# Four modulation pieces instead of seven in the first group, three in the recurrent output projection, and six orders of work

### What does this kernel compute?

```python
# first block: layer 0 is recurrent (HGRN2), layer 1 is forgetting attention (FoX)
shift, scale, gate = split(silu(c) @ mod_w[l] + mod_b[l], 3)      # modulation of layer l, c is one row of 1024
h = rms(x, norm_g[l]) * (1 + scale) + shift
# layer 0: q, f, i, g = split(h @ a_w_in, 4), each 2048 wide
#   logf = log(lb + (1 - lb) * sigmoid(f)); k = (1 - lb) * sigmoid(-f); chunks of 64 tokens, 16 heads of 128
#   o = causal (q*exp(b)) @ (k*exp(-b)).T @ i + state term;  y = (rms(o) * silu(g)) @ a_w_out
# layer 1: shift_kv, scale_kv = split(silu(c) @ kv_mod_w + kv_mod_b, 2)
#   k, v, forget = split(rms(x) * (1 + scale_kv) + shift_kv) @ kv_w;  q, g = split(h @ b_w_in, 2)
#   p = softmax(q @ k.T + F_t - F_s, causal);  y = ((p @ v) * silu(g)) @ b_w_out
x = x + gate * y
# second block, two layers, each: x = x + mixer(rms(x)); x = x + swiglu(rms(x), w1, w3, w2)
# even mixer: sparse attention (8 heads of 64, top 64 keys by an index score) beside a pooled mix of four windows,
#   concatenate([attention, pooled]) @ w_out
# odd mixer: stick-breaking attention, 16 heads of 64
```

### What does the change do?

Three modulation pieces leave the first group of the first projection (they stood after pieces 1 to 7, and now stand after 1, 3, 5 and 7). The list stays in order, so every later piece in the projection carries a modulation piece of a later place in the list, and the last three pieces stand after pieces 1, 3 and 5 of the output projection. The four pieces among the key pieces move among the value pieces. Six orders change with it: the start (a small identity of its own for the transpose of c, the vector rows issued by ScalarE, x asked for earlier, the first norm ahead of a modulation column); the order of state and score mask in the recurrence; the late splits of the forgetting softmax; the sparse selection, in which the second query norm moves into the middle; the split of the pooled rows, from VectorE to GpSimd; and ScalarE's last split in the stick-breaking attention.

```diff
@@ -55,13 +55,16 @@
-        if (1 <= n < 8 or n in (16, 18, 19, 21, 22, 23) or n >= 24) and mods:
+        if n in (1, 3, 5, 7, 16, 18, 19, 21, 22, 23) or 24 <= n < 31:
             pieces.append(("mod", *mods.pop(0)))
-    pieces += [("a_out", n) for n in range(8)]
+    for n in range(8):
+        pieces.append(("a_out", n))
+        if n in (1, 3, 5):
+            pieces.append(("mod", *mods.pop(0)))
     mods = [(m, q) for m in (14, 15) for q in range(2)]
...
         pieces.append(("kv", n))
-        if 1 <= n <= 4:
+        if n in (8, 10, 12, 14):
             pieces.append(("mod", *mods.pop(0)))
@@ -217,6 +220,10 @@
+        def mod_bank(m):
+
+            return ps[:, m % 2 if m in (12, 13) else 6 + m % 2, :]
+
         def square_bank(n):
@@ -238,6 +245,7 @@
         silu_c_ready = sem("silu_c_ready")
+        eps_written = sem("eps_written")
         unit_ready = sem("unit_ready")
@@ -530,6 +538,7 @@
         c_row = work[0:KD, 2 * P:3 * P]
+        c_ident = work[0:KD, 3 * P:3 * P + KD]
         ROWS_A = sum(n for _, n in VEC_A)
@@ -633,6 +642,14 @@
                 pool.tensor_tensor(mixed[:, g, :], mixed[:, g, :], u[:, PAD:], ALU.subtract).then_inc(st("ev_mixed"), 1)
+            for pair in range(2):
+                wait_read(pool, "ev_pool", pair)
+                c = slice(OUT2 + 4 + 2 * pair, OUT2 + 6 + 2 * pair)
+                full = pooled[:, 2 * pair:2 * pair + 2, :]
+                pool.tensor_copy(act_hi[:, c, :], full).then_inc(st("ev_pool_hi"), 1)
+                pool.wait_ge(st("ev_pool_hi"), pair + 1)
+                pool.tensor_tensor(act_lo[:, c, :], full, act_hi[:, c, :].bitcast(F32), ALU.subtract)\
+                    .then_inc(st("ev_pooled"), 1)
             for c in range(HE // 2):
@@ -874,7 +891,7 @@
                     pe.wait_ge(mod_read, m - 1)
-                bank = ps[:, 6 + m % 2, :]
+                bank = mod_bank(m)
                 pe.wait_ge(mod_summed, 2 * (m + 1))
@@ -885,16 +902,16 @@
-            pe.wait_ge(c_in, 16)
+            pe.wait_ge(c_in, 32)
+            pe.transpose(ps[:, 5, 0:KD], c_row, c_ident).then_inc(c_turned, 1)
             pe.wait_ge(ident_in, 16)
-            pe.transpose(ps[:, 5, 0:KD], c_row, ident[0:KD, 0:KD]).then_inc(c_turned, 1)
             pe.wait_ge(rows_a_in, 16 * len(VEC_A))
...
             mod_columns(1)
+            norm(0)
             mod_columns(2)
-            norm(0)
             mod_columns(3)
@@ -970,7 +987,7 @@
             pe.wait_ge(unit_free["v"], before("v", unit[0] - 1))
-            pe.wait_ge(mod_read, 14)
+            pe.wait_ge(mod_read, 12)
             for i in range(HA + 3):
@@ -991,8 +1008,11 @@
                 out_half("a_out", k, False, False)
+                if k in (6, 12):
+                    mod_columns(12 if k == 6 else 13)
             pe.wait_ge(st("ot_split"), HA)
             out_last("a_out", (HA - 3, HA - 2, HA - 1), THREE)
+            pe.wait_ge(mod_read, 14)
@@ -1021,10 +1041,11 @@
                     head_square_sums(ones_r, n - 1)
-                for m in mod_end.get(("kv", n), ()):
-                    mod_columns(m)
             for n in range(4):
                 project_tokens("v", "kv", KV, (lambda: head_square_sums(ones_r, 7)) if n == 0 else None)
+                for piece in (8 + 2 * n, 9 + 2 * n):
+                    for m in mod_end.get(("kv", piece), ()):
+                        mod_columns(m)
             bank = open_unit("forget")
@@ -1359,6 +1380,7 @@
             sp.dma_start(c_row, a["c"].rearrange("a (r c) -> (a r) c", c=P)).then_inc(c_in, 16)
+            sp.dma_start(c_ident, const[0:KD, 0:KD]).then_inc(c_in, 16)
             for n in range(len(PIECES)):
@@ -1366,8 +1388,6 @@
                 if n == 2:
-                    vector_rows(sp, VEC_A, vec_rows[0], rows_a_in)
-                if n == 3:
                     sp.dma_start(x[:, :, :], a["x"][0].rearrange("(t p) n -> p t n", p=P)).then_inc(x_in, 16)
@@ -1451,6 +1471,8 @@
             act.activation(silu_c, ps[:, 5, 0:KD], ACT.Silu).then_inc(silu_c_ready, 1)
+            vector_rows(act, VEC_A, vec_rows[0], rows_a_in)
+            act.wait_ge(eps_written, 1)
             norm(0, SELF, scale0, shift0)
@@ -1754,7 +1776,7 @@
                     take_queries(1 + p // 2)
-                advance(last_v + NSPLIT + 2 * p - 1)
+                advance(last_v + NSPLIT + 2 * p - (p < HO // 2))
                 if p >= 1:
@@ -1793,7 +1815,7 @@
                             mod_sum(piece[1], piece[2])
-                            if piece[2] == 1 and piece[1] not in (4, 14):
+                            if piece[2] == 1 and piece[1] not in (4, 12, 14):
                                 mod_take(piece[1] - 1)
@@ -1904,7 +1926,7 @@
-            dve.memset(eps_t, EPS)
+            dve.memset(eps_t, EPS).then_inc(eps_written, 1)
             dve.wait_ge(silu_c_ready, 1)
@@ -1912,10 +1934,10 @@
             for m in range(1, 4):
-                if m == 3:
+                mod_sum(m, 0)
+                if m == 2:
                     rstd_diagonal(0, 0)
                     rstd_diagonal(0, 1)
-                mod_sum(m, 0)
                 mod_sum(m, 1)
@@ -1979,7 +2001,7 @@
             advance(last_ag + NSPLIT - 1)
-            mod_take(13)
+            mod_take(11)
             dve.wait_ge(unit_free["a"], before("a", FIRST["a_g"] + 7))
@@ -2006,13 +2028,6 @@
                     advance(last_ag + NSPLIT + i - HA - 2)
-                if i < HA:
-                    dve.wait_ge(st("att_ready"), i + 1)
-                    if i >= 2:
-                        dve.wait_ge(st("o_ready"), i - 1)
-                    dve.copy_predicated(att_sb[:, i % 2, :, :], att_mask[:, :, :],
-                                        ps[:, 4 + i % 2, 0:T].rearrange("p (t c) -> p t c", t=2))\
-                        .then_inc(st("att_masked"), 1)
                 if 1 <= i < HA + 1:
@@ -2026,15 +2041,23 @@
                     ins.then_inc(st("state_saved"), 1)
+                if i < HA:
+                    dve.wait_ge(st("att_ready"), i + 1)
+                    if i >= 2:
+                        dve.wait_ge(st("o_ready"), i - 1)
+                    dve.copy_predicated(att_sb[:, i % 2, :, :], att_mask[:, :, :],
+                                        ps[:, 4 + i % 2, 0:T].rearrange("p (t c) -> p t c", t=2))\
+                        .then_inc(st("att_masked"), 1)
             advance(first_half[AT[("kv", 0)]] - 1)
+            mod_take(13)
             add_y(0, True, first_half[AT[("kv", 0)]])
...
-            def normed(stage, i, n, dst, gain):
-
-                bank = unit_of(stage, i)
+            def normed(stage, i, n, dst, gain, ahead=True):
+
+                bank = unit_of(stage, i) if ahead else unit_bank(FIRST[stage] + i)
@@ -2117,7 +2140,7 @@
                         .then_inc(st("fx_max"), 1)
-                if i < HA + 5:
+                if i < HA:
                     advance(last_g + NSPLIT - 1 + i)
@@ -2136,6 +2159,8 @@
                     ins.then_inc(st("fx_prob"), 1)
+                if HA <= i < HA + 5:
+                    advance(last_g + NSPLIT - 1 + i)
             advance(first_half[AT[("ev_qi", 0)]] - 1)
@@ -2158,7 +2183,7 @@
-            def choose(q, n, splits):
+            def choose(q, n, splits, meanwhile=None):
@@ -2171,6 +2196,8 @@
                     advance(splits[TOPK // 8])
+                if meanwhile is not None:
+                    meanwhile()
                 dve.tensor_scalar(sel_eq[:, 0:n], score[:, q], least, None, ALU.is_equal)
@@ -2182,15 +2209,6 @@
                 link(dve.tensor_tensor(ev_bias_t[:, q], sel_gt[:, 0:n], causal[:, q], ALU.add))
-
-            def split_pooled(pair):
-                wait_read(dve, "ev_pool", pair)
-                c = slice(OUT2 + 4 + 2 * pair, OUT2 + 6 + 2 * pair)
-                full = pooled[:, 2 * pair:2 * pair + 2, :]
-                dve.tensor_copy(act_hi[:, c, :], full).then_inc(st("ev_pool_hi"), 1)
-                dve.wait_ge(st("ev_pool_hi"), pair + 1)
-                dve.tensor_tensor(act_lo[:, c, :], full, act_hi[:, c, :].bitcast(F32), ALU.subtract)\
-                    .then_inc(st("ev_pooled"), 1)
@@ -2217,13 +2235,12 @@
             normed("ev_q0", 0, 16, evq[:, 0:2, :], ev_q_gain)
-            choose(Q0, P, {1: last_i + 10, 4: last_i + 11})
-            normed("ev_q1", 0, 17, evq[:, 2:4, :], ev_q_gain)
-            normed("ev_k", 0, 18, evk, ev_gain[:, 1:2])
+            choose(Q0, P, {1: last_i + 10, 4: last_i + 11},
+                   lambda: normed("ev_q1", 0, 17, evq[:, 2:4, :], ev_q_gain, False))
+            normed("ev_k", 0, 18, evk, ev_gain[:, 1:2], False)
             first_out = first_half[AT[("ev_out", 0)]]
-            split_pooled(0)
+            advance(first_out + 1)
             ds_maxima(0)
-            split_pooled(1)
             advance(first_out + 2)
@@ -2290,6 +2307,8 @@
                     dve.tensor_copy(o_full[HD2:P, c % 2, :], sb_bank(2 * c + 1)[HD2:P, 0:T]).then_inc(st("sb_out"), 1)
```

(2 more changed lines are left out.)

### What does the profiler show before the change?

How to read it: one execution, slowest core, us unless ns; L and a number is a source line. 1 busy time by engine, 2 the same in 40 slices (tenths; PEclk the granted TensorE clock), 3 DMA queues, 4 the chain that set the end, 5 groups by cost and what they waited for, 6 DMA issues and landing times.

```text
span 1233.2 us, 19137 instructions
## 1 busy us (share of the span) xinstructions
PE 1165.0 (94%) x7413; PEld 1044.4 (85%) x7413; DVE 828.6 (67%) x1340; ACT 662.8 (54%) x1096; POOL 163.1 (13%) x192
## 2 busy tenths in 40 slices
PE   2899999999989999999999889999999998999998
PEld 2887899998789899998789578888888986888887
DVE  6888998766577454566559757666664665666664
ACT  2447733465466554675455664455564666544452
POOL 0200000055015000243105000000000452000000
PEclk9999999999989999999999999999999999999999
DMA  9996679902557556433443336556545333565552
GB/s 324 298 290 226 218 266 293 344 7 81 161 187 239 173 179 198 137 104 103 154 137 113 129 115 198 193 179 203 179 163 171 103 115 122 174 205 183 192 179 95
DMA packets 154266, 219.82 MB, mean 178 GB/s; under 512 B 5884, under 2 KB 114848, under 8 KB 154176
## 3 DMA queue, kind: packets, MB, share of 16 engines
q1 hardware_dynamic: 153072, 216.43, 54.1%
q0 software_dynamic: 1104, 2.16, 0.5%
HBM read 217.53 MB, written 1.05 MB: 177 GB/s over the span
## 4 chain that ended last, share of the span: by engine, by line
PE 72%; DVE 13%; DMA 8%; ACT 5%; issue 2%; POOL 1%; SPq 0%; DVEq 0%; ACTq 0%; POOLq 0%
PE ps L737 12%; PE ps L741 6%; PE ps L725 6%; PE ps L729 5%; PE ps L726 5%; PE ps L803 5%; PE ps L804 5%; PE ps L808 5%; DMA raw_weights<-in_a_w_in 5%; DVE w_lo L1799 4%; DVE acc L1883 3%; PE ps L774 2%; PE ps L776 2%; PE ps L782 2%; ACT w_hi L1395 2%
## 5 line engine op out<-in xcount | busy, mean ns | idle before, releaser
L1799 DVE TENSOR_TENSOR w_lo<-raw_weights,w_hi 128x1024 fp32r<-128x1024 f32 x348 | 430.9, 1248 | 218.6 <-ACT w_hi L1395 216.9
L1395 ACT ACTIVATE w_hi<-raw_weights 128x1024 fp32r<-128x1024 f32 x348 | 363.5, 1055 | 266.3 <-DMA raw_weights<-in_a_w_in 94.4
L725 PE MATMUL ps<-act_both,w_hi 128*128 128x256 f32 x960 | 241.5, 289 | 5.3 <-ACT w_hi L1395 5.1
L726 PE MATMUL ps<-act_both,w_hi 128*128 128x256 f32 x960 | 237.7, 285 | 0.0
L725 PEld LDWEIGHTS ps<-act_both,w_hi 128*128 128x128 f32 x960 | 185.6, 193 | 11.0 <-issue 9.5
L726 PEld LDWEIGHTS ps<-act_both,w_hi 128*128 128x128 f32 x960 | 185.7, 193 | 1.4 <-issue 1.0
L737 PE MATMUL ps<-act_both,w_hi 128*128 128x512 f32 x672 | 167.8, 392 | 0.0
L737 PEld LDWEIGHTS ps<-act_both,w_hi 128*128 128x128 f32 x672 | 121.9, 189 | 22.5
L729 PE MATMUL ps<-act_both,w_lo 128*128 128x256 f32 x960 | 135.1, 284 | 0.0
L729 PEld LDWEIGHTS ps<-act_both,w_lo 128*128 128x128 f32 x960 | 124.3, 192 | 0.2 <-DVE w_lo L1799 0.2
L803 PE MATMUL ps<-w_hi,act_both 128*128 128x512 f32 x296 | 116.9, 395 | 0.6 <-DVE act_both L2192 0.3
(11 more groups left out here) (283 smaller groups left out, 1634.1 us busy)
## 6 DMA issues: line engine op xcount, KB each, us to landing
raw_weights<-in_ffn_w SPq DMA_DIRECT2D x66, 1024.0 KB, 5.2
raw_weights<-in_a_w_in SPq DMA_DIRECT2D x32, 1024.0 KB, 5.9
raw_weights<-in_mod_w SPq DMA_DIRECT2D x24, 1024.0 KB, 5.4
raw_weights<-in_kv_w SPq DMA_DIRECT2D x16, 1024.0 KB, 5.7
raw_weights<-in_b_w_in SPq DMA_DIRECT2D x16, 1024.0 KB, 5.7
raw_weights<-in_od_w_qkv SPq DMA_DIRECT2D x12, 1024.0 KB, 5.1
raw_weights<-in_kv_mod_w SPq DMA_DIRECT2D x8, 1024.0 KB, 5.7
raw_weights<-in_a_w_out SPq DMA_DIRECT2D x8, 1024.0 KB, 5.0
```

The source lines that it names most:

```text
L725: pe.matmul(dst, wh[:, k, :], act_hi[:, base + k, :], start=(k == 0), stop=False)
L726: pe.matmul(dst, wh[:, k, :], act_lo[:, base + k, :], start=False, stop=False)
L1395: act.activation(half_view(w_hi, s), HALVES[s][2], ACT.Copy).then_inc(hi_done, 1)
L1799: dve.tensor_tensor(half_view(w_lo, s), HALVES[s][2], half_view(w_hi, s).bitcast(F32), ALU.subtract).then_inc(lo_done, 1)
```

### How long did it take before?

| what | value |
|---|---|
| median of 3 runs | 1234.24 us (1233.48 to 1235.05) |
| profiled execution, its own time | 1235.02 us |
| span of its trace | 1233.2 us |
| TensorE matmul busy | 1165.0 us (94%) |
| TensorE weight load busy | 1044.4 us (85%) |
| VectorE / ScalarE / GpSimd busy | 828.6 / 662.8 / 163.1 us |
| DMA | 219.82 MB, mean 178 GB/s |
| chain that ended last | PE 72%, DVE 13%, DMA 8%, ACT 5% |

### Did it help?

Run time went down by 1.7%.

The kernel after the change takes 1212.26 us (median of four, 1212.22 to 1217.94) against 1234.11 us before: a ratio of 0.9834, with a 95% interval from 0.9805 to 0.9863. The forecast was 1224 us, with a range of 1217 to 1232.

The account below looks back on a forecast made before the run. TensorE was taken to set the end almost everywhere, the weight stream the start. Terms 0.5 + 4 + 3.5 + 2 + 1 + 0.5 made 11.5 us, taken as 10: 1224 us, range 1217 to 1232.

Parts of the forecast that it names:

- TensorE sets the end, so only its waits can be won: Whole kernel: TensorE is busy 94% of the span; only its waits and the order of loads and splits can be won.
- The start gives 0.5 us: Kernel start, bound by the weight stream: earlier transpose and input load give 0 to 2 us, counted as 0.5.
- The first group gives 4 of 7.8 us of waits: First projection: three pieces fewer take 4 us of 5.1 us waits on rounded weights and 2.7 us on the low part.
- The output projection hides the three pieces: Recurrent output projection: it shows hardly any wait for weights and should hide the three pieces it gets.
- The key projection gives 3.5 us: Key projection: of TensorE's 4.6 us wait for GpSimd's low squares, about 3.5 us go with the pieces moved.
- The late key weight waits for a slot that a vector sum of a modulation piece holds: Key projection: the low squares' chain goes back to a key weight landing 5.91 us after that sum freed its slot.
- The softmax gives 2 us: Softmax: of the 3.1 us of waits on scaled probabilities, 2 us should go.
- The sparse attention gives 1 us: Before the sparse logits: 1 of 1.8 us of waits goes, since GpSimd's slower split may give part back.
- Stick-breaking gives 0.5 us: Stick-breaking attention: it adds an estimated 0.5 us of gain.
- The recurrence was not in the sum: Recurrence: no gain term in the sum; named only for modulation pieces holding ring slots in the 1237 us slower case.
- Some of the sum will reappear: Whole sum: some of the 11.5 us reappears at the next wait, so 10 us is taken.

### Why was the prediction wrong?

The prediction had the direction and the places, but 10 us where 21.9 us were measured. The main cause of the gain is the new places of the modulation pieces: with them alone, and none of the six orders, the kernel ran at 0.9901 of the time before (0.9875 to 0.9928), about 12 us, against 0.9834 for the whole change. The rest is the orders, above all in the recurrence, the stick-breaking attention and the softmax. The step that failed is the price of a late weight: the prediction took part of TensorE's listed waits and nothing for its slow matmuls, 3.5 us in the key projection where 9.1 us went. It also put the recurrence at nothing (3.2 us) and the stick-breaking attention at 0.5 us (3.7 us), and then took 1.5 us off the sum.

**TensorE sets the end, so only its waits can be won.** Held for the end: TensorE's share of the chain that ended last went from 72% to 82%. As a bound on the gain it was too tight: of the 22.7 us by which the span fell, TensorE's idle time gave 14.4 us, and 8.3 us had counted as busy.

**The start gives 0.5 us.** It gave 0.8 us at the first product of the first projection. But the same orders won 2.9 us in the first group while seven pieces still stood there; with the new places that gain is taken already.

**The first group gives 4 of 7.8 us of waits.** This term was too small, though 2.1 of the 7.8 us lay in later groups of the projection and did not go. From the first product to the end of the token group 114.5 us became 104.4. Idle time accounts for 5.7 us (3.0 and 2.7 us before, 0.03 us in all after). The mean granted clock was 0.97 before in both groups, which is 0.03 of 114.5 us or 3.4 us of lost work, against 0.03 of 48.9 us or 1.5 us after: 1.9 us. What is left is largely TensorE's column sums of the pieces that moved, and these come back later. Putting the seven pieces back cost 7.2 us in this stretch, and 4.3 us in all.

**The output projection hides the three pieces.** It hid their loads and VectorE's sums, but not TensorE's: two column sums, each 0.95 us of TensorE's own time in the trace, have nothing to hide behind. The stage took 56.7 in place of 54.7 us.

**The key projection gives 3.5 us.** This is the largest term that was mis-sized. The stage went from 46.5 to 37.4 us, and the value projection, which took over the column sums, got 1.4 us longer. TensorE's idle time went from 4.6 us to nothing, all of it and not three quarters; and the clock, 0.89 before and 0.96 after, is 5.1 against 1.5 us of lost work. The prediction read the waits and did not price the clock: behind the 3.4 us wait for GpSimd in the key projection the same matmuls started 0.21 us apart, at the 1.2 GHz level, where after the change they started 0.12 us apart, at the 2.4 GHz level. TensorE behind that wait in the kernel before (start us, us, instruction), then the same matmuls after:

```profile
365.92 0.79 PE L1011 MATMUL ps<-big_rounded,cst_matrices 128*128 128x512 f32 x1 [3.41 <-POOL big_rounded L599]
...
366.93 0.41 PE L725 MATMUL ps<-act_both,w_hi 128*128 128x256 f32 x1
367.15 0.41 PE L726 MATMUL ps<-act_both,w_hi 128*128 128x256 f32 x1
```

```profile
350.95 0.28 PE L742 MATMUL ps<-act_both,w_hi 128*128 128x256 f32 x1
351.07 0.28 PE L743 MATMUL ps<-act_both,w_hi 128*128 128x256 f32 x1
```

The Trainium skill, "TensorE: Matmul & The Clock Gate", section "HAM oscillation — how this bites in real kernels", describes this: a wait for data lets the engine throttle, and the next work starts slow; the 0.21 and 0.12 us agree. Before the change the stage was as long as its weights took to come. The chain that ended last has no matmul in it from 336 to 383 us before, and nothing but matmuls from 332 to 372 us after:

```profile
by line: DMA raw_weights<-in_kv_w 27.3%; DVE acc L1883 14.6%; issue 10.7%; ACT w_hi L1395 8.8%; DVE work L1832 8.5%; DVE w_lo L1799 7.3%; DVE act_both L1837 4.5%; POOL big_rounded L599 4.3%; ACT work L1563 2.3%; ACT big_rounded L1564 2.1%; 
```

```profile
by line: PE ps L742 26.4%; PE ps L743 26.4%; PE ps L746 24.9%; PE ps L725 6.1%; PE ps L727 5.8%; PE ps L734 4.8%; PE ps L1032 2.9%; PE ps L1031 2.9%
```

In this stage, then, slow matmuls did not add to the late weights; they filled time that would have been idle. With the four pieces put back among the key pieces TensorE idled 5.0 us at a clock of 0.96, the stage took 44.7 us and the kernel 0.9912 of the time before; when only a quarter of their bytes was loaded as well, it idled 7.1 us at a clock of 1.00 and the stage took 45.2 us. So the listed waits alone understate what goes when the weights come in time.

**The late key weight waits for a slot that a vector sum of a modulation piece holds.** Half right. With the four pieces back and only one of the four row products of each taken, the key projection gained back 1.8 of the 7.3 us that the returned pieces had cost; with a quarter of their bytes it gained nothing. A key weight landed 5.9 us after its slot came free with the pieces back, 9.0 us with the short sums and 6.0 us with a quarter of the bytes, so the best account of the loss is the slot itself, one of three, that a modulation piece occupies in front of the next weight. That was argued from these runs, and not shown by a kernel with more slots or by one without both the sums and the bytes.

**The softmax gives 2 us.** It gave 2.7 us; the wait on the probabilities fell from 3.1 to 0.9 us.

**The sparse attention gives 1 us.** It lost 2.9 us. The stretch with the index selection, into which the second query norm moved, won 1.9 us; no run tested that order alone. GpSimd's split of the pooled rows, which the prediction named as a risk of part of the gain, stands in a stretch that got 4.8 us longer: its two instructions took 1.59 and 2.12 us where VectorE's took 0.42 and 0.69 us, TensorE waited 3.1 us, and the clock over that stretch was 0.72. With the split back on VectorE the stretch was 3.4 us shorter.

**Stick-breaking gives 0.5 us.** It gave 3.7 us. A wait of 2.3 us at the last output chunks went, and so did the slow matmuls around it: the clock was 0.86 over 12.3 us before and 1.00 over 8.6 us after. With the new places alone, and ScalarE's last split where it was before, the stretch took 12.1 us.

**The recurrence was not in the sum.** It gave 3.2 us; with the new places alone and the old order it took 44.1 us, as long as before. The list of waits shows almost nothing there (0.9 us), because the profile models where matmuls end, so that a short wait of each head passes as busy time. It shows in the period of a head: VectorE's state copies start 2.90 us apart before and 2.69 us after, and over 16 heads that is 3.4 us. Before, VectorE waited 0.78 us in each head for TensorE ahead of the score mask, with the state work queued behind that mask. The kernel before, VectorE (start us, us, instruction, idle before and its releaser):

```profile
255.77 0.44 DVE L2013 COPY_PREDICATED work<-att_mask,ps 128x256 f32<-128x256 int32 x1 [0.78 <-PE ps L959]
256.11 0.28 DVE L2021 COPY work<-ps 128x128 f32<-128x128 f32 x1
...
259.01 0.28 DVE L2021 COPY work<-ps 128x128 f32<-128x128 f32 x1
```

The kernel after:

```profile
246.70 0.28 DVE L2036 COPY work<-ps 128x128 f32<-128x128 f32 x1
...
249.39 0.28 DVE L2036 COPY work<-ps 128x128 f32<-128x128 f32 x1
```

**Some of the sum will reappear.** The step taken last, from 11.5 to 10 us, went the wrong way. Part did reappear (2.0 us of column sums, 4.8 us at the pooled split), but the freed stages gave more than their listed waits.

### What carries over to other kernels?

A stage that waits for late weights loses its idle time and, as far as its clock fell, part of its busy time: read the idle time and the granted clock of the stretch together, and price both. In an in-order ring with few slots count the slot that a side load holds, and not only its bytes or its sums (here the best account, not shown); the four pieces put back among the key pieces cost 7.3 us there, and gave back 1.4 us in the value projection. Where a loop repeats, compare the period of one turn and not the list of waits, which hides short ones.

### What did the runs show of the hardware?

The granted clock does not follow from the code alone, nor from the length of one wait. At the entry of the key projection TensorE waited 1.90 us in the kernel after and in the one with the four pieces back; behind it the matmuls started 0.21 us apart in the first and 0.12 us apart in the second. Inside that stage a wait of 3.41 us before the change had a clock of 0.50 for 6.8 us around its end and behind it, one of 3.27 us with the pieces back had 3.4 us of it, and two of 3.39 and 3.40 us with a quarter of their bytes had none.

Equal code also waits differently. With the same code up to there, TensorE waited 0.69 us as the recurrence opened in the trace of the kernel after, 2.70 us in the one with the four pieces back and 2.96 us in the one with the pooled split back on VectorE; the recurrence then took 40.8, 42.3 and 43.4 us, the longer two with a half-clock stretch at their start. Single traces differ by as much as the smaller terms here.

VectorE's multiply-adds of two operands took longer beside GpSimd. In the key projection of the kernel before, three of them took 3.31 us while GpSimd ran its subtraction, and four took 3.11 us without:

```profile
352.08 3.31 DVE L1883 SCALAR_TENSOR_TENSOR acc<-raw_weights,small,acc 128x512 f32<-128x512 f32 x3
...
357.70 3.11 DVE L1883 SCALAR_TENSOR_TENSOR acc<-raw_weights,small,acc 128x512 f32<-128x512 f32 x4
```

```profile
352.75 1.30 POOL L599 TENSOR_TENSOR big_rounded<-work,big_rounded 128x512 fp32r<-128x512 f32 x1 [14.54 <-ACT big_rounded L1564]
```

The Trainium skill, "SBUF — State Buffer", section "SBUF: two separate sides", says that a VectorE instruction with two operands in that memory and a GpSimd instruction that reads it lock each other out of a shared pair of ports; the 1 us of delay agrees. GpSimd's durations vary too: its cast and its subtraction of 128x512 took 0.60 and 1.30 us in the key projection of the kernel before, and 1.59 and 2.12 us in the pooled split of the kernel after. So work moved from VectorE to GpSimd was not free here, and its price is not read from one place alone.
